# Scans with keys and values stacked on 128 rows, and one gram product for four matrices

**Profiler page.** The page is one execution under the profiler, slowest core; times in us unless marked ns, Lnnn a source line. Parts: engine busy times, 40 slices in busy tenths (PEclk is TensorE's granted clock), DMA queues, the critical chain, the costliest instruction groups (busy, mean ns, idle before and its releaser), DMA issues.

```text
span 2710.5 us, 71758 instructions
## 1 busy us (share of the span) xinstructions
PE 2518.7 (93%) x30328; PEld 2374.9 (88%) x30328; DVE 1825.8 (67%) x3160; ACT 1108.5 (41%) x2233; POOL 1076.7 (40%) x855
## 2 busy tenths in 40 slices
PE   4999999999999998888888887999799999999998
PEld 3899999999999996667677667999799999999998
DVE  4475675856857564565555546799777679678787
ACT  3434244342443413344444443443453353443534
POOL 1233232332323323233333324656456556565662
PEclk8999999999999999999999998999889999999999
DMA  8333425435244265344454446454223233334231
GB/s 317 105 106 113 147 76 172 129 92 171 72 156 143 72 210 140 109 134 137 139 157 146 129 156 184 131 172 107 63 50 91 78 98 74 79 80 103 68 79 71
DMA packets 282428, 329.03 MB, mean 121 GB/s; under 512 B 76288, under 2 KB 215936, under 8 KB 273664
## 3 DMA queue, kind: packets, MB, share of 16 engines
q1 hardware_dynamic: 274448, 278.30, 33.4%
q0 software_dynamic: 5904, 39.32, 7.0%
q10 hardware_dynamic: 1760, 6.82, 0.6%
HBM read 221.47 MB, written 91.36 MB: 115 GB/s over the span
## 4 chain that ended last, share of the span: by engine, by line
PE 82%; DVE 8%; issue 5%; ACT 2%; DMA 2%; SPq 1%; POOL 0%; DVEq 0%; ACTq 0%; POOLq 0%
PE inv L1000 10%; PE gbank L1000 10%; PE ser L1000 9%; PE su L1000 9%; PE gbank L1491 8%; PE inv L1491 7%; PE ser L1491 7%; PE su L1491 7%; PE ser L1162 5%; PE gbank L1162 3%; PE su L1162 3%; PE inv L1162 2%; PE gbank L1203 1%; DVE a_sum L2399 1%; DMA ring<-in_wblocks 1%
## 5 line engine op out<-in xcount | busy, mean ns | idle before, releaser
L982 POOL TENSOR_TENSOR w_lo<-raw_w,w_hi 128x512 fp32r<-128x512 f32 x264 | 426.4, 1629 | 370.0 <-ACT w_hi L1834 370.0
L882 POOL TENSOR_TENSOR wsp<-ring,wsp 128x1024 fp32r<-128x1024 f32 x67 | 215.0, 3208 | 644.3 <-ACT wsp L1593 644.3
L1834 ACT ACTIVATE w_hi<-raw_w 128x512 fp32r<-128x512 f32 x264 | 165.5, 634 | 262.6 <-PE ser L1491 98.3
L1000 PE MATMUL ser<-xn_hi,wsp 128*128 128x384 f32 x816 | 217.4, 339 | 5.7 <-POOL xn_lo L888 5.7
L1491 PE MATMUL gbank<-a_hi,w_hi 128*128 128x288 f32 x616 | 186.9, 303 | 30.1 <-POOL w_lo L982 18.2
L1000 PE MATMUL gbank<-xn_hi,wsp 128*128 128x384 f32 x800 | 213.2, 340 | 0.2 <-issue 0.2
L930 POOL TENSOR_TENSOR tt<-xt,ttm 128x256 f32<-128x256 f32 x72 | 48.3, 672 | 415.3 <-DVE xt L2217 415.3
L1000 PE MATMUL su<-xn_hi,wsp 128*128 128x384 f32 x800 | 210.5, 338 | 0.8 <-issue 0.8
L1000 PE MATMUL inv<-xn_hi,wsp 128*128 128x384 f32 x800 | 210.6, 338 | 0.0
L1820 ACT ACTIVATE a_hi<-a_sum 128x1152 fp32r<-128x1152 f32 x88 | 103.2, 1174 | 223.5 <-DVE a_sum L2407 78.2
L1491 PE MATMUL gbank<-a_hi,w_lo 128*128 128x288 f32 x616 | 185.5, 301 | 0.0
(11 more groups left out here) (396 smaller groups left out, 7518.7 us busy)
## 6 DMA issues: line engine op xcount, KB each, us to landing
ring<-in_wblocks SPq DMA_DIRECT2D x107, 512.0 KB, 5.3
ub<-op_d SPq DMA_DIRECT2D x144, 256.0 KB, 2.9
raw_w<-in_wquads SPq DMA_DIRECT2D x33, 1024.0 KB, 4.9
raw_w<-in_wquads POOLq DMA_DIRECT2D x22, 1024.0 KB, 9.2
op_d<-ar SPq DMA_DIRECT2D x32, 576.0 KB, 5.4
op_d<-bk SPq DMA_DIRECT2D x32, 576.0 KB, 6.2
raw_w<-in_wquads SPq DMA_DIRECT2D x44, 256.0 KB, 3.7
raw_w<-zsum POOLq DMA_DIRECT2D x11, 1024.0 KB, 13.0
```

The costliest lines, as they stand in the source:

```text
L882: GT(wsp[s % 2][1][:], ring[(N_ADA_RING + s) % RING][:], wsp[s % 2][0][:].bitcast(F32), ALU.subtract).then_inc(S["wsplit_lo"], 1)
L982: GT(w_lo[n % 4][:], src, w_hi[n % 4][:].bitcast(F32), ALU.subtract).then_inc(S["wl_ok"], 1)
L1000: return nc.tensor.matmul(out, lhsT, rhs, start=start, stop=stop)
L1834: A(w_hi[s][:], raw_of(op)[:, m, :].rearrange("p (k c) -> p k c", k=KH), ACT.Copy).then_inc(S["wh_ok"], 1)
```

**Starting point.**

| What | Value |
|---|---|
| three runs, us | 2705.48, 2711.31, 2714.87 (median 2711.31) |
| the profiled execution's own time | 2712.27 us |
| its span in the profile | 2710.5 us, 71758 instructions |
| TensorE (PE) busy over the span | 2518.7 us (93%), 30328 product records |
| VectorE / ScalarE / GpSimd busy | 1825.8 / 1108.5 / 1076.7 us |
| the scan, 1021.70 to 1630.50 | 608.80 us, PE busy 523.49 us (15970 records) |
| VectorE / ScalarE / GpSimd busy in the scan | 342.73 / 253.25 / 182.97 us |
| instruction queue among the DMA queues | 244 packets, 4.00 MB |

**Computes.**

```python
def step(S, inp):
    r_t, w_t, k_t, v_t, a_t, b_t = inp
    sa = jnp.einsum('bhvk,bhk->bhv', S, a_t)
    S = S * w_t[:, :, None, :] + sa[..., None] * b_t[:, :, None, :] + v_t[..., None] * k_t[:, :, None, :]
    return S, jnp.einsum('bhvk,bhk->bhv', S, r_t)
...
wkv_scan(s0, r, decay, kd, v, -kk, kk * a, reverse)
```

**Change tried.** The two bands of 64 rows that held different tokens of a chunk are used together. The operands lie in memory as `a, r, b, k` for each half chunk, so one product of 128 key columns (b and k) with 128 query columns (a and r) gives four matrices, and a visit is 4 products of 64 rows instead of 12. Its result has b's tokens on rows 0 to 63 and k's on 64 to 127. The values are loaded to the half of the rows opposite to u's, into `uv`; ScalarE writes u beside them, one instruction per direction; `serial_s` and `serial_y` then do u and v in one product over 128 rows. `left` and `right` swap their operands, `ltc` and `lm` on GpSimd hold both bands (256 elements instead of 128 in each row). Each direction's four operands go out in one transfer instead of four. In TensorE's loop `serial_u(s, 0)` now stands ahead of `gram(s + AHEAD, 0)`.

```diff
-        ltc = [sb(sc, f"ltc{q}", [P, 2, HD]) for q in range(3)]
-        lm = [[sb(sc, f"lm{q}{lev}", [P, 2, HD]) for lev in range(FIRST, LEVELS)] for q in range(2)]
+        ltc = [sb(sc, f"ltc{q}", [P, 2, 2, HD]) for q in range(2)]
+        lm = [[sb(sc, f"lm{q}{lev}", [P, 2, 2, HD]) for lev in range(FIRST, LEVELS)] for q in range(2)]
...
+        A_AT, R_AT, BK_AT = [[2 * C * n + x for n in range(2)] for x in (0, SC, 2 * SC)]
...
-                sp.dma_start(vb[q][:, d, :], v_d[p, chunk(d, j)]).then_inc(u_in[q], 16)
+                for n, b in enumerate(halves_of):
+                    sp.dma_start(uv[q][halves_of[1 - n], d, n, :], v_d[p, chunk(d, j), b, :]).then_inc(u_in[q], 16)
...
             def gram(v, d):
...
-                for h in range(2):
-                    hs = halves_of[h]
-                    for n, b in enumerate(halves_of):
-                        smm(gbank[halves_of[n ^ h], h, 0:SC], u[hs, d, 0, b], u[hs, d, 2, b], True)
-                for h in range(2):
-                    hs = halves_of[h]
-                    for b in halves_of:
-                        smm(gbank[b, h, SC:2 * SC], u[hs, d, 2, b], u[hs, d, 1, b], True)
-                for h in range(2):
-                    hs = halves_of[h]
-                    for b in halves_of:
-                        ins = smm(gbank[b, h, 2 * SC:4 * SC].rearrange("p (a t) -> p a t", t=SC), u[hs, d, 3, b], u[hs, d, 0:2, b], True)
+                for n in range(2):
+                    for h in range(2):
+                        hs = halves_of[h]
+                        ins = smm(gbank[:, h, n * C:(n + 1) * C], u[hs, d, BK_AT[n]:BK_AT[n] + C], u[hs, d, A_AT[n]:A_AT[n] + C], True)
...
             def serial_s(u, k):
...
-                for x in (1, 0):
-                    if x == 0:
-                        pe.wait_ge(S["u_ok"], 2 * u + k + 1)
-                    for d in range(2):
-                        b = halves_of[side(d, k)]
-                        for h in range(2):
-                            ins = smm(ser[halves_of[h], d, SY_S[k]:SY_S[k] + HD], tok[u % TOKS][b, h, 2 * d + x, :],
-                                      vb[q][b, d, halves_of[h]] if x else up[k][b, h, :], x == 1 and k == 0)
-                        if x == 0:
-                            ins.then_inc(S["s_full"], 1)
+                for d in range(2):
+                    x = side(d, k)
+                    pe.wait_ge(S["u_ok"], 4 * u + 2 * k + d + 1)
+                    for h in range(2):
+                        ins = smm(ser[halves_of[h], d, SY_S[k]:SY_S[k] + HD], tok[u % TOKS][:, d, x, halves_of[h]], uv[q][:, d, x, halves_of[h]], k == 0)
+                    ins.then_inc(S["s_full"], 1)
...
             def serial_y(u, k):
...
-                for x, part in enumerate((1, 3)):
-                    for d in range(2):
-                        z = side(d, k)
-                        b = halves_of[z]
-                        for h in range(2):
-                            ins = smm(ser[halves_of[h], d, z * SC:(z + 1) * SC], vb[q][b, d, halves_of[h]] if x else up[k][b, h, :], g[b, d, h, part, :], False)
+                for d in range(2):
+                    z = side(d, k)
+                    for h in range(2):
+                        ins = smm(ser[halves_of[h], d, z * SC:(z + 1) * SC], uv[q][:, d, z, halves_of[h]], g[:, d, h, 2 * z + 1, :], False)
...
+                if serial:
+                    serial_u(s, 0)
                 if ahead:
                     gram(s + AHEAD, 0)
-                if serial:
-                    serial_u(s, 0)
                 if inverses:
                     left(s)
...
             def u_out(u, k):
                 act.wait_ge(S["u_full"], 2 * u + k + 1)
-                A(up[k][:], su[:, :, UU[k]:UU[k] + HD], ACT.Copy).then_inc(S["u_ok"], 1)
+                for d in range(2):
+                    x = side(d, k)
+                    b = halves_of[x]
+                    A(uv[u % LOADS][b, d, x, :].rearrange("p (h v) -> p h v", v=HD), su[b, :, UU[k]:UU[k] + HD], ACT.Copy).then_inc(S["u_ok"], 1)
```

More of the change, by code:

```diff
@@ L150 @@
 LOADS = 7
+LANDS = 16 * 7
 TOKS = 2
@@ L367, in flow_step @@
         rt, kt, vn, vf, cct, cv, kk = (sb(dense, n, [P, T]) for n in ("rt", "kt", "vn", "vf", "cct", "cv", "kk"))
-        ar0, bk0, ar1, bk1, kd = ([sb(dense, f"{n}_{d}", [P, T]) for d in range(2)] for n in ("ar0", "bk0", "ar1", "bk1", "kd"))
+        opd = [sb(dense, f"opd_{d}", [P, NC, 8, SC]) for d in range(2)]
+        ar0, ar1, bk0, bk1 = ([opd[d][:, :, slice(*at), :] for d in range(2)] for at in ((0, 8, 4), (1, 8, 4), (2, 8, 5), (3, 8, 3)))
+        kd = [sb(dense, f"kd_{d}", [P, T]) for d in range(2)]
         wl = sb(dense, "wl", [P, T])
@@ L660, in inverse_out @@
                             rows = block_rows(b ^ h, q)[1]
-                            sp.dma_start(x_d[p, :, rows, h, cs], sub_y(p)[part, h, :, :]).then_inc(S["x_out"], 16)
+                            sp.dma_start(x_d[p, :, rows, b, cs], sub_y(p)[part, h, :, :]).then_inc(S["x_out"], 16)
             def unit_half(v, d):
@@ L668, in unit_half @@
                     if j == 0:
-                        for n in ("ar00", "ar01", "ar10", "ar11", "bk00", "bk01", "bk10", "bk11", "v"):
+                        for n in ("op0", "op1", "v"):
                             sp.wait_ge(S["so_" + n], 16 * (p + 1))
@@ L704, in _ @@
                             inverse_out(p - 1)
-                        for x in OPERANDS:
-                            operand_out(p, x)
+                        for d in range(2):
+                            operands_out(p, d)
                     if name == "za":
@@ L1244, in right @@
                     to = slice(RIGHT + x * HD, RIGHT + (x + 1) * HD)
-                    for h in range(2):
-                        for i in range(2):
-                            b = halves_of[h]
-                            ins = smm(inv[halves_of[i], h, to], tc[b, x, i, :], p1[b, i, x, :], True)
+                    for i in range(2):
+                        for b in halves_of:
+                            ins = smm(inv[b, i, to], p1[b, i, x, :], xtb[b, x, i, :], True)
                 ins.then_inc(S["dt_full"], 1)
@@ L1259, in ur_keys @@
                     for d in range(2):
-                        b = halves_of[side(d, k)]
+                        z = side(d, k)
+                        b = halves_of[1 - z]
                         for h in range(2):
-                            ins = smm(su[halves_of[side(d, k) ^ h], h, UR[k]:UR[k] + HD], g[b, d, h, 2, :], vb[q][b, d, halves_of[h]], k == order[0])
+                            ins = smm(su[halves_of[z ^ h], h, UR[k]:UR[k] + HD], g[b, d, h, 2 * z, :], uv[q][b, d, z, halves_of[h]], k == order[0])
                     if k == 1:
@@ L1278, in ur_state @@
                         hs = halves_of[h]
-                        ins = smm(su[halves_of[x ^ h], h, UR[k]:UR[k] + HD], ub[q][hs, d, 0, halves_of[x]], state[k][hs, d, :], False)
+                        ins = smm(su[halves_of[x ^ h], h, UR[k]:UR[k] + HD], ub[q][hs, d, A_AT[x]:A_AT[x] + SC], state[k][hs, d, :], False)
                 ins.then_inc(S["ur_full"], 1)
@@ L1302, in y_state @@
                     for hs in halves_of:
-                        ins = smm(ser[hs, d, x * SC:(x + 1) * SC], state[k][hs, d, :], ub[q][hs, d, 1, halves_of[x]], False)
+                        ins = smm(ser[hs, d, x * SC:(x + 1) * SC], state[k][hs, d, :], ub[q][hs, d, R_AT[x]:R_AT[x] + SC], False)
                 ins.then_inc(S["ys_full"], 1)
@@ L1471, in _ @@
                 mean(*x)
[L1472 removed]
+            pe.wait_ge(S["u_ok"], 4 * UNITS)
             pe.wait_ge(S["xa_ok"], TAIL[0][2])
@@ L1628, in k_factor @@
                     act.wait_ge(S["fill_full"], FL.full(p - 1, "bon"))
-                A(kd[d][:], bk0[d][:], ACT.Identity, scale=half[:, 4:5], bias=half[:, 5:6]).then_inc(S["kf_ok"], 1)
+                A(a4(kd[d][:]), bk0[d], ACT.Identity, scale=half[:, 4:5], bias=half[:, 5:6]).then_inc(S["kf_ok"], 1)
             def decays(p, d):
@@ L1649, in _ @@
                 for kind in "wa":
-                    if p:
+                    if p and kind == "w":
                         for d in range(2):
-                            act.wait_ge(S[f"so_{'ar0' if kind == 'w' else 'bk0'}{d}"], 16 * p)
+                            act.wait_ge(S[f"so_op{d}"], 16 * p)
                     for name, cg in LOW_RANK:
@@ L1658, in _ @@
                             act.wait_ge(S["fill_full"], FL.full(p, name, cg))
-                            A(dst[:, cols(cg)], banks[FL.bank(p, name, cg)][:, :GN], ACT.Tanh, scale=0.5, bias=half[:, b:b + 1]).then_inc(ev["A"], 1)
+                            A(dst[:, G * cg:G * cg + G, :, :], a4(banks[FL.bank(p, name, cg)][:, :GN]), ACT.Tanh, scale=0.5, bias=half[:, b:b + 1]).then_inc(ev["A"], 1)
                 for d in range(2):
                     own(p, f"w{d}")
```

(13 more changed lines are left out.)

86 lines of the change are left out of this document (39 added, 47 removed).

**Effect.** The kernel needs nearly the same time, 0.33% more.

The changed kernel takes **2725.64 us** (median of 9 runs, 2720.54 to 2731.61) beside 2716.52 us for the kernel before (9 runs, the three known ones among them, 2705.48 to 2720.91): ratio 1.0033, with a 95% interval of 1.0017 to 1.0050. It is slower by a third of a per cent. The profiled execution took 2723.73 us.

The account below looks back on a forecast made before the run. The scan was taken as bound by waits along TensorE's small products, no engine at its peak. From 2710.5 us: 22 off for issue, 11 added for gram and u copy, some 12 off for shorter groups: 2688, 8 in 10 between 2642 and 2722.

Parts of the forecast that it names:

- the issue time goes: Scan, TensorE: 29% fewer product records take 29% off about 77 us of issue time, 22 us or more.
- the time of the products would hardly move: Scan, TensorE: products over twice or four times the area take about the same time in total; only issue time was counted.
- shorter groups: Scan, TensorE: shorter product groups, with issue waits that go entirely, take off some 12 us.
- the wider copies on GpSimd have slack: GpSimd: its wider copies have slack; no cost was charged for them.
- the order: Scan, TensorE: first u product ahead of the first gram, which starts about 0.35 us later; second gram waits some 0.2 more.
- the later gram and the second copy of u: Scan: first gram later, u copy in two instructions of about 0.28 us; together 0.15 us a unit, 11 us.
- slack in the operand stage: Operand stage before the scan, TensorE near 100% busy: it has slack; no cost was charged.

**Why the prediction was wrong.**

The prediction was 2688 us, with a range of 2642 to 2722 and a chance of 0.73 for faster; measured were 2725.64 us beside 2716.52, slower by 0.33% (0.17 to 0.50).

**Main cause.** Fewer and larger products took away the time in which TensorE waited for instructions, and nearly as much came back as time of the products themselves. An ordinary unit of the scan (one neither at the start or end of a pair nor with the extra work of its middle) with no wait marked grew from 6.62 to 7.81 us, by 1.19; what waits and a lower clock added to that in the mean ordinary unit fell from 1.64 to 0.21 us (8.26 less 6.62, and 8.02 less 7.81), by 1.43. What was left of the gain, 10 us over the 41 ordinary units, was lost at the seven changes of pair, 17.7 us, where TensorE waits longer for the pair's first state and its clock falls behind that wait. Three runs that removed one of these losses stood level with the kernel before, in place of 1.0033 (1.0017 to 1.0050): with GpSimd's `lm` halved in width in the first units of the pairs 0.9996 (0.9979 to 1.0014), with a gram visit moved into the wait 1.0009 (0.9993 to 1.0026, which still meets the interval of the changed kernel), and with the gram products at 64 columns again, which shortens every unit, 1.0000 (0.9986 to 1.0013).

**Right: the issue time goes.** The forecast was 22 us or more off some 77 us. The chain's "issue" fell from 12.7% to 4.0% between 1100 and 1600 us, and TensorE's issue waits there, 51.6 us before, are gone from the view of its waits. That was more than forecast.

**The step that failed: that the time of the products would hardly move.** It was argued from 24 gram records in 0.47 us and 16 half-size output records in 0.23 us, as if time followed the area, and the sum even took off some 12 us for shorter groups. After the change 8 gram records of 64 rows by 128 columns take 0.65 us, and 8 output records over 128 rows 0.38. The second step of the inverse, which the prediction left out, went from 0.28 to 0.61 us with the same 16 records: the swap of its operands left them on two of the array's four quarters, and spread over four they took 0.39. Putting the three forms back one by one made a unit of 7.81 us without a marked wait shorter by 0.27 (gram), 0.25 (state and output products) and 0.22 (inverse), all three together by 0.76. Over the 59 or so units of these 500 us that is 45 us, against the 51.6 us of issue waits saved. The unit of 7.05 us still has 0.23 us of waiting for the copy of `ur` and 0.21 for the gram's bank, about what parts it from the 6.62 us of before. With all three back the issue waits returned too (29.8 us in that stretch, mean ordinary unit 8.33 us), so neither form is free.

Part of this is the change of tile shape: the state product of 8 records takes 0.28 us ahead of an output group of 128x64, and 0.17 at the same place in the run that put those groups back to 64x64; the inverse's 16 records on four quarters take 0.39 us ahead of such a group and 0.28 ahead of a small one. A unit has about 17 such changes instead of 7. The run that took two of them out left the unit at 7.83 us, since TensorE then waited for the serial chain, so what a change is worth in the kernel's time isn't shown. The Trainium skill, in "TensorEngine Tiling (Array Packing)", Key Properties, says that a change of tiling mode drains TensorE and that different tiles can work in parallel. The trace agrees with both: about 0.11 us for a change, and 16 gram records on four 64x64 tiles pass in 0.45 us where 8 on larger tiles take 0.65.

**The second step that failed: that the wider copies on GpSimd have slack.** On the average they have (GpSimd is busy 41% of the span). But at the start of a pair VectorE makes the first state in two small steps on TensorE's path, at the moment at which GpSimd's `lm` runs, now 256 elements wide. In the pair followed here the 128x2 scaling rose from 0.17 to 0.58 us, TensorE's wait from 0.86 to 1.31 (over the seven pairs from a mean of 0.84 to 1.34), and the granted clock of these units fell from 1.00 to between 0.71 and 0.84 in six of seven. Followed through one of them, the clock is 1.00 up to the end of the wait at 1417.76, 0.60 in the next stretch, 0.50, which is 1.2 GHz, from 1419 to 1423, and 1.00 again from 1425 on. The extra wait is some 0.5 us a pair; most of the rest of the loss is the clock: a first unit takes 9.33 us at 1.00 and 10.53 to 12.12 below it. That the idle time and not the width itself brings the clock down is shown by the run with work in the wait, which kept the late state (0.59 us for the scaling) and had 1.00 in all seven. But the length of the wait alone doesn't decide it: one of the six fell behind a wait of 1.04 us, with a scaling of 0.17 us, and the kernel before kept 1.00 behind one of 1.15.

The Trainium skill, in "SBUF — State Buffer", SBUF: two separate sides, says that VectorE, in some modes or with two inputs in SBUF, and GpSimd take a shared pair of ports as a lock for a whole instruction, and the later one blocks. The trace fits: in six pairs the scaling starts just behind an `lm` and ends within 0.03 us of its end (0.58 to 0.65 us), in the seventh it starts 0.05 us ahead of it and takes 0.17; with the narrow `lm` it took 0.35 us in the pair followed here. Whether this scaling runs in such a mode no run here shows.

**Of no weight: the order.** The prediction charged 11 us to the later gram and the second copy of u. With the old order put back the unit without a marked wait was 7.87 us instead of 7.81, and the kernel at 1.0037. The second copy of u was put back alone in no run, so its share isn't shown.

**Also failed, in the trace: slack in the operand stage.** The first gram comes 10.2 us later; issue waits ahead of it rose from 1.6 to 8.8 us, behind small products near the large transfer. With the second direction's transfer sent later they fell to 2.3 us and the first gram came at 1010.61 us instead of 1019.48. But that run stood at 1.0034, no better, so what these microseconds are worth in the time of the kernel stays open. That they count is suggested by the profiles of the three runs that stood level with the kernel before: their scans are 11.0 to 12.9 us shorter than its 621.07, and their first grams 13.0 to 19.0 us later. Open, too, is why the run with the state and output products in bands was slower (1.0069) than its shorter scan suggests, and why the inverse on four quarters alone, with 0.22 us less a unit, stood at 1.0031.

**What to carry to other kernels.**

Price a merged product by a row of its own shape: on 64x64 tiles the products of different quarters overlap, and a product over two quarters, or next to another shape, can cost more than the records that it saves; where TensorE is short of instructions the merge still pays, so the two have to be put into one sum. Before an engine is said to have slack, look at what runs beside its widened instruction at the rare moments when another engine's small step is all that TensorE waits for. Half a microsecond more of waiting was followed here by a lower clock that cost 1.2 to 2.8 us in six of seven units, and 0.65 us of work moved into the wait took 2.2 us off such a unit.

**What the runs showed of the hardware.**

- An issue wait can fall inside a group of equal products: 0.92 us between the 11th and the 12th of 16 records, and the profile shows nothing that they waited for. These waits came with records, not with busy time: between the first gram and the last output product the kernel before has 16,161 records (532 us busy) and 51.6 us of such waits in 500 us, the run with all forms small again 15,002 (535 us) and 29.8 us, the changed kernel 11,618 (593 us) and none in the view.
- The same wait doesn't bring the clock down each time. After waits of 1.31 to 1.38 us for the pair's first state it fell in four units and stayed at 1.00 in a fifth; in the kernel before TensorE was busy for 0.08 us of the 2 from 1143 to 1145, and the clock stayed at 1.00 then and up to 1152.
- A VectorE step of 128x2 elements took between 0.17 and 0.65 us in the same kernel, by what GpSimd did beside it: 0.17 where it started 0.05 us ahead of GpSimd's product, the longest where it started 0.04 us behind one.
